# Modulation weights loaded in wider rows, and the first normalised activations made in one run: a diffusion step on one Trainium2 core

## The chip, the cores and the metric

The kernel runs on one core of a Trainium2 chip. The metric is the time of one execution on the device, in microseconds (us). The core has a matmul engine (TensorE; PE in rows, PEld for its weight loads), a vector engine (VectorE, DVE), a scalar engine (ScalarE, ACT), GpSimd (POOL) and SyncE (SP), which here only issues transfers. Tiles lie in SBUF (128 partitions); matmuls write into PSUM, eight banks of 512 fp32 columns.

## The reference

One layer of a hybrid backbone over 128 context and 256 latent tokens of width 1024, all in fp32. What matters here is its first part:

```python
def ada_mod(cond, w_mod, b_mod):
    m = jax.nn.silu(cond) @ w_mod + b_mod
    return m.reshape(cond.shape[0], N_MOD, 1, D_MODEL)
...
    h = rms_norm(x, norm1_g) * (1 + mod[:, 1]) + mod[:, 0]
    u = h @ w_in
...
    x = x + mod[:, 2] * (merged @ w_out)
    h2 = rms_norm(x, norm2_g) * (1 + mod[:, 4]) + mod[:, 3]
    x = x + mod[:, 5] * hier_moe(h2, ...)
```

Six modulation vectors of 1024 come out of a 1024 x 6144 matrix (25 MB), for two conditions (context and latent). Vector 0 (shift) and vector 1 (scale) are needed before the first projection; vectors 2 to 5 only later. Behind the projection stand attention, a Fourier branch, a gated convolution of width 31, a merge, and a mixture of 32 experts (100 MB of weights).

## The kernel before

All 384 tokens are kept transposed: features on partitions, tokens on the free axis. The order of the work on each engine is written out by hand.

**Weights.** SyncE loads weights into a ring of six slots of 1 MB (`raw`, L578), in the order of the list `SLOTS`; before it refills a slot it waits for the last use of what was in it (`mod_done` for a modulation slot, `w_lo` for others). A modulation slot holds 256 output columns of `w_mod` for all 1024 rows: each of 128 partitions takes eight runs of 256 columns, 1 KB each. The list starts with six modulation slots, `uf` (the Fourier group of `w_in`), two modulation slots, `uc` (convolution inputs). Slots 0 to 3 are the shift, 4 to 7 the scale, taken in turns (`MOD_FIRST` = 0, 4, 1, 5, 2, 6, 3, 7), so that a quarter of both is known after every two slots. The later sixteen stand between the slots of q, k and v.

**Modulation.** `mod_slot` (L1585) makes eight matmuls of 32 x 256: k-tiles 0 to 3 go to the four groups of 32 PSUM partitions, 4 to 7 add to them. `mod_row` copies the 128 x 256 to SBUF on ScalarE (L696). `mod_turn` (L1593) makes two matmuls of it with a small matrix `fold`, which adds the four groups and turns columns onto partitions. `mod_finish` on VectorE (L1054) adds `b_mod`; L1060 makes 1 + scale.

**h.** Two feature tiles (k) at a time, VectorE makes h from the normalised x (`h32`, L1075, context and latent tokens apart), ScalarE the high part (`h_hi`, L701), VectorE the low part (`h_lo`, L1080). Weights are split in the same way, `w_hi` on ScalarE (L525) and `w_lo` on VectorE (L535), three chunks ahead of TensorE; each product is three matmuls (L1548 to L1550). The `uf` projection is made by tokens (`token_chunk`: two chunks of 36 matmuls of 256 columns). Modulation slots 6 and 7 are computed in the middle of it.

**The window behind it.** A list `WINDOW` gives all engines the same order: chunks of uc, q, k, v (24 matmuls of 384 columns, or 36 of 256), behind each a modulation slot ahead of which the turn of the slot before stands; seven taps of the convolution on VectorE (L1139) per chunk; the Fourier steps. The first v chunk of the second half waits for `v_tok` (L1188), which VectorE copies behind its next low split. ScalarE's queue also issues the loads of the DFT tables (L726 to L728), `ck_tok` (L716) and `cv_tok` (L723).

## Time and profile before

| | |
|---|---|
| runs of the kernel before | 670.62, 669.6, 666.04 us; median 669.6 |
| the profiled execution | 668.43 us |
| its span (first to last instruction) | 665.9 us |
| mean granted TensorE clock | 0.975 |
| busy, share of the span | PE 92%, PEld 65%, DVE 48%, ACT 32%, POOL 3% |
| bytes from HBM | 161.46 MB, 246 GB/s over the span |

The span is what the rows below cut up; some 2.5 us of the execution lie outside it. PE's 92% is an average over stages: it says that the span can be shortened mainly where PE waits, or where PE's own work gets less.

### The profile page before, as it was taken

To read this page: it belongs to the slowest core of one execution; us is meant where nothing else is said; L and a number is where in the kernel's file an instruction comes from. 1 tells how busy PE (TensorE), PEld (TensorE's weight loads), DVE (VectorE), ACT (ScalarE), POOL (GpSimd) and SP (SyncE) were. 2 spreads that over 40 slices of the span, in tenths; PEclk is the share of its full clock that TensorE was granted. 3 is DMA by queue.
4 is the path that set the end of the run, shared out by engine and by line. 5 is a ranking of instruction groups with operands and counts; after the bars stand their busy time and mean duration, and the time that the engine had idled before them with its cause. 6 is when DMAs were issued, how large, how long until landed. Compare 5 with 4: busy or idle time off the path is not lost.

```text
span 665.9 us, 9405 instructions
## 1 busy us (share of the span) xinstructions
PE 615.0 (92%) x3566; PEld 432.0 (65%) x3566; DVE 321.6 (48%) x686; ACT 214.1 (32%) x418; POOL 22.6 (3%) x37
## 2 busy tenths in 40 slices
PE   2879999979999999999999999999999999997884
PEld 1668878978999999899988743444444443432242
DVE  1644266984857666264644725323333332341026
ACT  4523333313646455244432411212213121301123
POOL 1000006000000000000021100000000000000000
PEclk9989999989999999999999889999999999999888
DMA  9997779886207405535049949699999999999912
GB/s 302 340 313 254 247 264 322 272 250 185 84 1 209 117 1 146 171 127 190 1 132 321 304 157 357 247 331 367 367 386 348 367 367 384 350 368 367 376 66 95
DMA packets 152543, 164.11 MB, mean 246 GB/s; under 512 B 10404, under 2 KB 140856, under 8 KB 152504
## 3 DMA queue, kind: packets, MB, share of 16 engines
q1 hardware_dynamic: 147560, 161.18, 73.8%
q10 hardware_dynamic: 4944, 2.39, 1.3%
q8 instruction: 26, 0.43, 0.3%
q14 instruction: 13, 0.11, 0.1%
HBM read 161.46 MB, written 2.10 MB: 246 GB/s over the span
## 4 chain that ended last, share of the span: by engine, by line
PE 81%; DMA 7%; SPq 4%; DVE 4%; issue 2%; ACT 1%; ACTq 1%; DVEq 0%
PE ps L2024 16%; PE ps L1548 13%; PE ps L1550 12%; PE ps L1549 12%; PE ps L2048 8%; DMA raw<-w_in 3%; DMA raw<-w 3%; PE ps L1585 3%; SPq L578 2%; SPq L586 2%; DMA raw_o<-w 1%; PE ps L1995 1%; PE ps L2005 1%; PE ps L1996 1%; PE ps L1898 1%
## 5 line engine op out<-in xcount | busy, mean ns | idle before, releaser
L1548 PE MATMUL ps<-h_hi,w_hi 128*128 128x384 f32 x288 | 100.3, 348 | 0.3 <-DVE w_lo L535 0.3
L1550 PE MATMUL ps<-h_hi,w_lo 128*128 128x384 f32 x288 | 96.8, 336 | 0.0
L1549 PE MATMUL ps<-h_lo,w_hi 128*128 128x384 f32 x288 | 96.8, 336 | 0.0
L535 DVE TENSOR_TENSOR w_lo<-raw,w_hi 128x1024 fp32r<-128x1024 f32 (+1 forms) x66 | 71.2, 1091 | 30.3 <-ACT w_hi L525 29.6
L2024 PE MATMUL ps<-raw,xp 128*64 128x512 f32 x320 | 75.9, 612 | 2.9 <-DMA raw<-w 2.9
L525 ACT ACTIVATE w_hi<-raw 128x1024 fp32r<-128x1024 f32 (+1 forms) x66 | 61.6, 948 | 19.5 <-DMA raw<-w_in 16.8
L1548 PEld LDWEIGHTS ps<-h_hi,w_hi 128*128 128x128 f32 x288 | 54.3, 188 | 6.6 <-issue 4.5
L1549 PEld LDWEIGHTS ps<-h_lo,w_hi 128*128 128x128 f32 x288 | 54.3, 189 | 0.6 <-issue 0.5
L1550 PEld LDWEIGHTS ps<-h_hi,w_lo 128*128 128x128 f32 x288 | 54.1, 188 | 0.0
L2024 PEld LDWEIGHTS ps<-raw,xp 128*64 128x64 f32 x320 | 21.6, 139 | 42.2 <-issue 42.1
L1459 DVE SCALAR_TENSOR_TENSOR s_e<-th_e,ps 128x256 f32<-128x256 f32 x16 | 6.7, 418 | 70.3 <-ACT th_e L934 70.3
L1438 DVE SCALAR_TENSOR_TENSOR xT<-ps,modT,xT 128x128 f32<-128x128 f32 x80 | 28.0, 411 | 22.8 <-PE ps L2006 22.6
L1139 DVE SCALAR_TENSOR_TENSOR acc<-zpad,taps,acc 128x399 f32<-128x399 f32 x60 | 37.8, 697 | 0.0
L1473 DVE TENSOR_TENSOR y_lo<-ps,y_hi 128x1024 fp32r<-128x1024 f32 x15 | 18.4, 1225 | 40.0 <-ACT y_hi L951 40.0
L1548 PE MATMUL ps<-w_hi,h_hi 128*128 128x256 f32 x72 | 23.6, 327 | 8.8 <-DVE w_lo L535 6.3
L2024 PE MATMUL ps<-raw_o,xp 128*64 128x512 f32 x64 | 29.1, 598 | 1.9 <-DMA raw_h<-w 1.9
L2048 PE MATMUL ps<-raw_m,hdT 128*64 128x512 f32 x128 | 30.8, 625 | 0.0
L951 ACT ACTIVATE y_hi<-ps 128x1024 fp32r<-128x1024 f32 x15 | 15.4, 1024 | 46.0 <-PE ps L2048 46.0
L1585 PE MATMUL ps<-raw,condp 128*32 128x256 f32 x384 | 26.8, 398 | 0.0
L934 ACT ACTIVATE th_e<-ps 128x256 f32<-128x256 f32 x16 | 6.2, 384 | 58.9 <-PE ps L2024 58.9
L696 ACT ACTIVATE modrow<-ps 128x256 f32<-128x256 f32 x24 | 9.2, 383 | 46.7 <-PE ps L1585 46.7
L1548 PEld LDWEIGHTS ps<-w_hi,h_hi 128*128 128x128 f32 x72 | 15.7, 218 | 10.9 <-DVE w_lo L535 4.4
(354 smaller groups left out, 1125.6 us busy)
## 6 DMA issues: line engine op xcount, KB each, us to landing
raw<-w SPq DMA_DIRECT2D x80, 512.0 KB, 8.6
raw<-w_mod SPq DMA_DIRECT2D x24, 1024.0 KB, 9.1
raw_m<-w SPq DMA_DIRECT2D x16, 1024.0 KB, 10.8
raw<-w_in SPq DMA_DIRECT2D x28, 512.0 KB, 6.8
raw_o<-w SPq DMA_DIRECT2D x16, 512.0 KB, 9.3
raw<-w SPq DMA_DIRECT2D x8, 1024.0 KB, 9.7
raw<-w_in SPq DMA_DIRECT2D x7, 1024.0 KB, 9.1
raw<-w_out SPq DMA_DIRECT2D x4, 1024.0 KB, 6.2
```

What stands on the lines that cost most here:

```text
L525: act.activation(cut_chunk(w_hi, kind, i % SPLIT), raw_chunk(kind, s % RING, part), ACT.Copy).then_inc(hi_ready, 1)
L535: eng.tensor_tensor(cut_chunk(w_lo, kind, i % SPLIT), raw_chunk(kind, s % RING, part), cut_chunk(w_hi, kind, i % SPLIT).bitcast(F32), ALU. ...
L951: act.activation(y_hi[:], ps[:, 2:4, :].rearrange("p a n -> p (a n)"), ACT.Copy).then_inc(y_hi_ready, 1)
L1139: ins = dve.scalar_tensor_tensor(out=acc[:, a, :], in0=zpad[:, a, t:t + CO], scalar=taps[:, a, t:t + 1], in1=acc[:, a, :], op0=ALU.mult, o ...
L1438: dve.scalar_tensor_tensor(out=xT[:, k, a:b], in0=ps[:, bank, a:b], scalar=modT[:, 40 + k, which:which + 1], in1=xT[:, k, a:b], op0=ALU.mu ...
L1473: dve.tensor_tensor(y_lo[:], ps[:, 2:4, :].rearrange("p a n -> p (a n)"), y_hi[:].bitcast(F32), ALU.subtract).then_inc(y_ready, 1)
L1548: pe.matmul(out, a_hi, b_hi, start=start, stop=False)
L1549: pe.matmul(out, a_hi, b_lo, start=False, stop=False)
L1550: return pe.matmul(out, a_lo, b_hi, start=False, stop=stop)
L1585: ins = pe.matmul(out[q], condp[:, k, :], raw[:, s % RING, 256 * k:256 * k + 256], start=k < 4, stop=k >= 4)
L2024: ins = pe.matmul(ps[rows, p % 2, :], xp[:, k, x], moe_slot(BUF[s + e2])[:, w], start=k == 0, stop=k == KT - 1)
L2048: ins = pe.matmul(ps[rows, 2 + half, :], hdT[:, a, rows], moe_slot(BUF[s + e2])[:, w], start=a == 0, stop=a == 1)
```

## The change

It loads, per modulation slot, two k-tiles of all 1024 columns of one vector (two runs of 4 KB per partition) and not eight k-tiles of 256 columns. Four slots make a vector, one PSUM region of 128 x 256 collects it: group q of 32 partitions holds columns 256q to 256q+255. `mod_row` and `mod_turn` run once per vector (6 of each, before 24); the turn's two matmuls have 8 columns and use `ident`, and `fold` goes. Slots 0 to 7 come before `uf`. All eight tiles of h are then made in one run: even tiles of `h32` on VectorE, odd tiles on ScalarE (`act_h32`), with the first two weight splits in between. TensorE makes the `uf` projection in one piece behind it. The tables, `ck_tok` and `cv_tok` move to SyncE's queue.

```diff
-SLOTS = [("mod", j) for j in MOD_FIRST[:6]] + [("uf", 0)] + [("mod", j) for j in MOD_FIRST[6:]]
+N_VEC, VEC_SLOTS = 6, 4
+MOD_EARLY = 2 * VEC_SLOTS
+SLOTS = [("mod", j) for j in range(MOD_EARLY)] + [("uf", 0)]
...
-                return [(full, w_mod_v[:, :, 256 * j:256 * j + 256])]
+                v, i = j // VEC_SLOTS, j % VEC_SLOTS
+                return [(raw[:, r, :].rearrange("p (k c) -> p k c", k=2), w_mod_v[:, 2 * i:2 * i + 2, D * v:D * v + D])]
...
+                if (kind, j) == ("uc", 0):
+                    sp.wait_ge(xn_out, KT)
...
+                if (kind, j) == ("uc", 1):
+                    sp.dma_start(ck_tok[:], cache_k[0, 0].rearrange("h n d -> n h d")).then_inc(ck_in, 16)
+                if (kind, j) == ("k", 0):
+                    sp.dma_start(cv_tok[:], cache_v[0, 0].rearrange("h n d -> n h d")).then_inc(cv_in, 16)
...
+            def act_h32(k):
+                act.wait_ge(scale_ready, 1)
+                for a, b, which in SEG:
+                    ins = act.activation(h32[:, k, a:b], h32[:, k, a:b], ACT.Identity, scale=scale1[:, k, which:which + 1],
+                                         bias=modT[:, k, which:which + 1])
+                link(ins)
...
+            mod_row(0)
+            mod_row(1)
+            for k in range(0, KT, 2):
+                act_h32(k + 1)
+                high_h(k)
+                if k % 4 == 0:
+                    split_to(k // 4 + 1)
+                high_h(k + 1)
...
-                elif what == "mod":
-                    mod_row(n)
+                elif what == "mod" and n % VEC_SLOTS == VEC_SLOTS - 1:
+                    mod_row(n // VEC_SLOTS)
...
+            dve.wait_ge(mod_turned, 2)
+            mod_finish(KT, KT, 3, 0)
+            norm_scale(scale1[:], KT, KT, V_N1)
+            dve.tensor_copy(stats[:, 1, 7:8], eps_t[:]).then_inc(scale_ready, 1)
+            for k in range(0, KT, 2):
+                for a, b, which in SEG:
+                    ins = dve.tensor_scalar(h32[:, k, a:b], h32[:, k, a:b], scale1[:, k, which:which + 1],
+                                            modT[:, k, which:which + 1], ALU.mult, ALU.add)
+                ins.then_inc(h32_ready, 1)
+                if k >= 2:
+                    low_h(k - 1)
+                low_h(k)
+                if k % 4 == 0:
+                    split_to(k // 4 + 1)
+            low_h(KT - 1)
...
-                for k in range(KT):
-                    q = slice(32 * (k % 4), 32 * (k % 4) + 32)
-                    ins = pe.matmul(out[q], condp[:, k, :], raw[:, s % RING, 256 * k:256 * k + 256], start=k < 4, stop=k >= 4)
+                for k in range(2):
+                    for q in range(4):
+                        ins = pe.matmul(out[32 * q:32 * q + 32], condp[:, 2 * i + k, :],
+                                        raw[:, s % RING, D * k + 256 * q:D * k + 256 * q + 256],
+                                        start=i == 0 and k == 0, stop=i == VEC_SLOTS - 1 and k == 1)
...
                 elif what == "mod":
-                    if n > MOD_LATER[0]:
-                        mod_turn(n - 1)
+                    if n > MOD_EARLY and n % VEC_SLOTS == 0:
+                        mod_turn(n // VEC_SLOTS - 1)
                     mod_slot(n)
```

On TensorE, between the last turn of x (L1615) and the `uf` projection (L1548 and on), this stands before; `raw,condp` is a modulation slot, `fold,modrow` a turn, `xn_tok` the transposes of the normalised x:

```order
L1593 MATMUL ps<-fold,modrow 128x2 x2
L1585 MATMUL ps<-raw,condp 32x256 x8
L1600 MATMUL ps<-ident,xn_tok 128x128 x3
L1585 MATMUL ps<-raw,condp 32x256 x8
L1600 MATMUL ps<-ident,xn_tok 128x128 x3
L1593 MATMUL ps<-fold,modrow 128x2 x2
L1585 MATMUL ps<-raw,condp 32x256 x8
L1593 MATMUL ps<-fold,modrow 128x2 x2
L1585 MATMUL ps<-raw,condp 32x256 x8
L1593 MATMUL ps<-fold,modrow 128x2 x2
L1585 MATMUL ps<-raw,condp 32x256 x8
L1593 MATMUL ps<-fold,modrow 128x2 x4
```

And at the same place now:

```order
L1592 MATMUL ps<-raw,condp 32x256 x8
L1609 MATMUL ps<-ident,xn_tok 128x128 x3
L1592 MATMUL ps<-raw,condp 32x256 x8
L1609 MATMUL ps<-ident,xn_tok 128x128 x3
L1592 MATMUL ps<-raw,condp 32x256 x16
L1601 MATMUL ps<-ident,modrow 128x4x2 x2
L1592 MATMUL ps<-raw,condp 32x256 x24
L1601 MATMUL ps<-ident,modrow 128x4x2 x2
L1554 MATMUL ps<-w_hi,h_hi 128x256
```

All eight early slots now stand ahead of the projection, with two turns; before, five stood in this stretch with a turn for each, and two of the eight stood inside the projection.

On SyncE, from the first weight load on, this is the order before:

```order
L578 DMA raw<-w_mod 128x8x256 x6
L578 DMA raw<-w_in 128x8x256
L578 DMA raw<-w_mod 128x8x256 x2
L578 DMA raw<-w_in 128x8x128 x2
L578 DMA raw<-w_mod 128x8x256
L578 DMA raw<-w_in 128x8x128 x2
L578 DMA raw<-w_mod 128x8x256 x2
L578 DMA raw<-w_in 128x8x256
```

And this is it now:

```order
L574 DMA raw<-w_mod 128x2x1024 x8
L574 DMA raw<-w_in 128x8x256
L574 DMA raw<-w_in 128x8x128 x2
L578 DMA lat_w<-dft_lat 128x512 x2
L579 DMA ctx_w<-dft_ctx 128x256
L580 DMA feat_w<-dft_feat 128x256
L574 DMA raw<-w_mod 128x2x1024
L574 DMA raw<-w_in 128x8x128 x2
L582 DMA ck_tok<-cache_k 128x8x64
L574 DMA raw<-w_mod 128x2x1024 x2
```

The eight early modulation loads are together, `uf` is ninth and no longer seventh, and the tables follow the first half of `uc`.

On ScalarE, from the sixth copy of a modulation slot on, this stands before (`h_97` is `h32`):

```order
L696 ACTIVATE modrow<-ps 128x256
L701 ACTIVATE h_hi<-h_97 128x384 x2
L696 ACTIVATE modrow<-ps 128x256
L723 DMA cv_tok<-cache_v 128x8x64
L726 DMA lat_w<-dft_lat 128x512 x2
L727 DMA ctx_w<-dft_ctx 128x256
L728 DMA feat_w<-dft_feat 128x256
L701 ACTIVATE h_hi<-h_97 128x384 x2
L525 ACTIVATE w_hi<-raw 128x1024 x4
```

And behind the copies of the first two vectors now (`h_96` is `h32`):

```order
L702 ACTIVATE modrow<-ps 128x256 x2
L707 ACTIVATE h_96<-h_96,modT,scale_69 128x128
L707 ACTIVATE h_96<-h_96,modT,scale_69 128x256
L714 ACTIVATE h_hi<-h_96 128x384
L521 ACTIVATE w_hi<-raw 128x1024
L714 ACTIVATE h_hi<-h_96 128x384
L707 ACTIVATE h_96<-h_96,modT,scale_69 128x128
L707 ACTIVATE h_96<-h_96,modT,scale_69 128x256
```

The transfers that stood between the last two pairs of `h_hi` are gone from this queue, and ScalarE makes every second tile of h itself.

## Rows read from the trace of the kernel before

**Rows 1.** Page, chain that ended last: share of the span by engine

```profile
PE 81%; DMA 7%; SPq 4%; DVE 4%; issue 2%; ACT 1%; ACTq 1%; DVEq 0%
```

**Rows 2.** Windows: stretch, its length, busy us (instructions) per engine, clock, DMA share, GB/s

```profile
35.00:40.00 5.00, 5.00 (x36) 4.04 (x35) 0.81 (x3) 0.27 (x1) 0.00 (x0) 0.61 1.12 300
80.00:90.00 10.00, 8.34 (x67) 7.50 (x60) 2.77 (x6) 5.91 (x9) 0.00 (x0) 1.00 0.90 291
140.00:150.00 10.00, 6.08 (x43) 6.06 (x39) 7.52 (x11) 2.27 (x3) 0.00 (x0) 0.83 0.72 213
440.00:500.00 60.00, 59.69 (x275) 25.89 (x273) 20.95 (x38) 13.50 (x23) 0.00 (x0) 1.00 1.07 369
```

**Rows 3.** Timeline, TensorE, 31 to 53 us: start, us, [idle before <-releaser]

```profile
31.27 0.61 PE L1593 MATMUL ps<-fold,modrow 128*128 128x2 f32 x4 [1.29 <-ACT modrow L696]
34.26 0.55 PE L1548 MATMUL ps<-w_hi,h_hi 128*128 128x256 f32 x1 [2.38 <-DVE w_lo L535]
...
38.36 1.29 PE L1585 MATMUL ps<-raw,condp 128*32 128x256 f32 x16
39.59 0.38 PE L1548 MATMUL ps<-w_hi,h_hi 128*128 128x256 f32 x1
...
42.27 1.07 PE L1585 MATMUL ps<-raw,condp 128*32 128x256 f32 x16
...
48.63 0.39 PE L1548 MATMUL ps<-w_hi,h_hi 128*128 128x256 f32 x1 [2.49 <-DVE h_lo L1080]
...
52.27 0.46 PE L1548 MATMUL ps<-h_hi,w_hi 128*128 128x384 f32 x1
```

**Rows 4.** Timeline, the other engines and queues, 23 to 48 us

```profile
23.13 4.82 SPq L578 DMA_DIRECT2D raw<-w_mod  x2
...
31.68 2.00 ACT L525 ACTIVATE w_hi<-raw 128x1024 fp32r<-128x1024 f32 x2 [0.47 <-DMA raw<-w_in]
...
43.85 1.99 ACTq L726 DMA_DIRECT2D lat_w<-dft_lat  x2
...
44.99 0.36 DVE L1054 TENSOR_TENSOR modT<-ps,vec_t 128x4 f32<-128x4 f32 x2 [2.27 <-PE ps L1593]
...
45.64 1.25 DVE L1075 TENSOR_SCALAR h<-h,scale,modT 128x128 f32<-128x128 f32 x4
...
47.46 0.94 ACT L701 ACTIVATE h_hi<-h 128x384 fp32r<-128x384 f32 x2 [3.67 <-DVE h L1075]
```

**Rows 5.** Windows, DMA in the expert stage (columns as in rows 2)

```profile
456.00:458.00 2.00, 2.00 (x17) 1.41 (x17) 1.09 (x1) 1.58 (x4) 0.00 (x0) 1.00 1.02 406
466.00:468.00 2.00, 2.00 (x11) 0.49 (x9) 1.11 (x4) 0.39 (x1) 0.00 (x0) 1.00 1.10 350
```

**Rows 6.** Groups of instructions, 0 to 140 us: busy, mean ns of one | idle before

```profile
L535 DVE TENSOR_TENSOR w_lo<-raw,w_hi 128x1024 fp32r<-128x1024 f32 x18 | 21.8, 1220 | 18.4 <-ACT w_hi L525 18.4
L525 ACT ACTIVATE w_hi<-raw 128x1024 fp32r<-128x1024 f32 x18 | 18.7, 1053 | 11.8 <-DMA raw<-w_in 10.4 <-PE ps L1550 1.3
...
L696 ACT ACTIVATE modrow<-ps 128x256 f32<-128x256 f32 x20 | 7.7, 383 | 34.4 <-PE ps L1585 34.4
...
L1080 DVE TENSOR_TENSOR h_lo<-h,h_hi 128x384 fp32r<-128x384 f32 x8 | 4.3, 557 | 5.9 <-ACT h_hi L701 5.9
L701 ACT ACTIVATE h_hi<-h 128x384 fp32r<-128x384 f32 x8 | 4.0, 519 | 5.3 <-DVE h L1075 5.2
```

**Rows 7.** Chain of waits, 110 to 165 us: start, us, what; one turn of a slot

```profile
115.22 0.34 PE ps L1593 x4
```

**Rows 8.** Timeline, the wait of TensorE in the window of q, k and v

```profile
106.25 1.23 DVE L535 TENSOR_TENSOR w_lo<-raw,w_hi 128x1024 fp32r<-128x1024 f32 x1 [6.01 <-ACT w_hi L525]
...
141.78 1.23 DVE L535 TENSOR_TENSOR w_lo<-raw,w_hi 128x1024 fp32r<-128x1024 f32 x1 [0.75 <-ACT w_hi L525]
142.92 0.95 DVE L1188 COPY v_tok<-ps 128x768 f32<-128x768 f32 x1
...
143.97 0.36 PE L1548 MATMUL ps<-w_hi,h_hi 128*128 128x256 f32 x1 [3.92 <-DVE w_lo L535]
```

More of the change, by code:

```diff
@@ L231, in build @@
         condp = R.tile("condp", [P, KT, 32])
-        fold = R.tile("fold", [P, 2])
         raw_g = Region(R.at, 4 * SLOT).tile("raw_g", [P, SLOT])
@@ L713, in _ @@
                 act.activation(xT[:, k, :], ps[:, 6 + k % 2, 0:N], ACT.Copy).then_inc(x_ready, 1)
-                if k == 3:
-                    mod_row(0)
-            act.dma_start(ck_tok[:], cache_k[0, 0].rearrange("h n d -> n h d")).then_inc(ck_in, 16)
-            for n in range(1, 8):
-                mod_row(n)
-                if n in (3, 4, 6):
-                    high_h((3, 4, 6).index(n))
-                if n == 5:
-                    split_to(2)
-            act.dma_start(cv_tok[:], cache_v[0, 0].rearrange("h n d -> n h d")).then_inc(cv_in, 16)
-            act.wait_ge(xn_out, KT)
-            for a in range(2):
-                act.dma_start(lat_w[:, a, :], dft_lat[P * a:P * a + P, :]).then_inc(dft_in, 16)
-            act.dma_start(ctx_w[:], dft_ctx).then_inc(dft_in, 16)
-            act.dma_start(feat_w[:].rearrange("p a c -> p (a c)"), dft_feat).then_inc(dft_in, 16)
-            high_h(3)
+            mod_row(0)
[6 more added lines that the diff above has]
+                high_h(k + 1)
             def exp_unit(u):
@@ L1061, in norm_scale, with low_h @@
                                               op0=ALU.add, op1=ALU.mult))
-            for p in range(KT // 2):
-                if p >= 2:
-                    split_to(p - 1)
-                dve.wait_ge(mod_turned, 2 * p + 2)
-                mod_finish(2 * p, 2, 2 + p % 2, 0)
-                mod_finish(8 + 2 * p, 2, 2 + p % 2, 0)
-                dve.tensor_copy(stats[:, 1, 7:8], eps_t[:]).then_inc(mod_read, 1)
-                norm_scale(scale1[:, 2 * p:2 * p + 2, :], 8 + 2 * p, 2, V_N1 + 2 * p)
-                if p == 0:
-                    dve.wait_ge(xn_out, KT)
-                for k in (2 * p, 2 * p + 1):
-                    for a, b, which in SEG:
-                        ins = dve.tensor_scalar(h32[:, k, a:b], h32[:, k, a:b], scale1[:, k, which:which + 1],
-                                                modT[:, k, which:which + 1], ALU.mult, ALU.add)
-                    ins.then_inc(h32_ready, 1)
-                for k in (2 * p, 2 * p + 1):
-                    dve.wait_ge(h_hi_ready, k + 1)
-                    dve.tensor_tensor(h_lo[:, k, :], h32[:, k, :], h_hi[:, k, :].bitcast(F32), ALU.subtract)\
-                        .then_inc(h_ready, 1)
+            def low_h(k):
+                dve.wait_ge(h_hi_ready, k + 1)
+                dve.tensor_tensor(h_lo[:, k, :], h32[:, k, :], h_hi[:, k, :].bitcast(F32), ALU.subtract).then_inc(h_ready, 1)
+            dve.wait_ge(mod_turned, 1)
+            mod_finish(0, KT, 2, 0)
+            dve.wait_ge(xn_out, KT)
+            dve.wait_ge(mod_turned, 2)
[13 more added lines that the diff above has]
+            low_h(KT - 1)
             split_to(4)
@@ L1622, in _ @@
                     xn_turn(k - 2)
-            mod_turn(0)
-            for n in range(1, 6):
+            for n in range(1, MOD_EARLY):
                 mod_slot(n)
@@ L1777, in _ @@
                     if n == 0:
-                        mod_turn(23)
+                        mod_turn(N_VEC - 1)
                 elif what == "pv":
```

100 lines of the change are left out of this document (44 added, 56 removed).

## The prediction, made before the changed kernel was run

> **What bounds the kernel now.** I read the chain of waits first, by engine: it lies on TensorE for 81% and on DMA for 7% [rows 1]. So a saving counts where TensorE waits or where its own instructions go; the table of windows says where that is. In the stretches that the change touches TensorE is not busy throughout in two: 1.7 us of 80 to 90 us and 3.9 us of 140 to 150 us are idle [rows 2]. Before 53 us TensorE's timeline shows two more waits: 2.4 us up to 34.26, for the first split weights, and 2.5 us up to 48.63, for the last part of h [rows 3]. From 52.27, the first `uc` matmul, to the end of the window TensorE is in line with the chain except for those two waits. In the expert stage DMA is full (share 1.07 at 369 GB/s) and TensorE nearly so [rows 2]; its loads are released by TensorE's progress, so I take it that this stage starts earlier by what is won ahead of it, and neither gains nor loses itself.
>
> I count against the profiled execution, 668.4 us (span 665.9). It lies 1.2 us under the median of the runs, 669.6, and inside their 666.0 to 670.6. A measurement of this kernel can tell about 1% from no change, 6.7 us.
>
> **Part 1, the loads.** A modulation slot of 1 MB (1.049 million bytes) came in 1 KB rows and now comes in 4 KB rows. The expert stage has both kinds in one stream: stretches at 350 GB/s, where the weights come in 1 KB rows, and at 406 GB/s, where the second expert matrix comes in 4 KB rows [rows 5]. A slot then takes 2.58 us and not 3.00, 0.42 less. Behind seven slots' worth of weights ScalarE starts the first split at 31.7, released by the `uf` load, the seventh in the queue [rows 4]. In the new order the seventh is modulation slot 6, and six slots ahead of it and itself are cheaper by 7 x 0.42 = 2.9; `ck_tok`, 256 KB, shared that stretch from ScalarE's queue and now comes later, 0.7. So slot 6 lands at 28.1, slot 7 at 30.7, and `uf`, still in 1 KB rows, at 33.7. SyncE can issue the eighth load when the second slot has been computed, as it did at 23.1 for the slot after `uf` [rows 4]; that is ahead of its turn. Bounds: 350 GB/s for all rows puts slot 7 at 34.0; slots 6 and 7 cannot be computed much ahead of 30, as TensorE reaches them behind its earlier ones.
>
> The Trainium skill's page "DMA: Bandwidth & Descriptors" (section "Specifications") speaks against this part: it says that transfers reach line rate from 512 B on, and that the HBM side limits a core to about 358 GB/s. The trace disagrees on the second, 406 GB/s over two microseconds [rows 5]. By the rule a slot would save under 0.1 us, and the outcome is near that of rival B.
>
> **Part 2, from slot 7 to h.** Slot 7 costs 1.07 us on TensorE, as the slot at 42.27 did [rows 3], its copy 0.38 [rows 6], the turn 0.61 as at 31.27 [rows 3], VectorE's small operations 0.65, the distance from 44.99 to 45.64 [rows 4]. So 30.7 + 2.7 = 33.4 is when h can start, all eight tiles at once. Durations for the run: h of one tile 0.63 on VectorE (four instructions in 1.25 [rows 4]); on ScalarE, whose instruction of this kind the trace lacks, an estimate of 0.66 for two instructions of 128 and 256 columns, from the copies of 256 and 384 columns at 0.38 and 0.52 [rows 6]; bounds 0.5 and 1.3, which over four tiles move the end by -0.6 to +2.6. The copies to `h_hi` take 0.52 each, `h_lo` 0.56, a weight split 1.05 on ScalarE and 1.22 on VectorE [rows 6]. Laid out in program order:
> - ScalarE: tile 1 to 34.1, `h_hi` 0 to 34.6, split of `uf` to 35.6. VectorE's low split then ends at 36.9, where TensorE starts (before: 34.26).
> - VectorE in sum: four tiles 2.5, eight `h_lo` 4.5, two low splits 2.4, and about 1.6 of waits at hand-overs; the last `h_lo` at 44.4 (before: 48.63, where ScalarE's `h_hi` came 0.6 us behind the end of h at 46.9, since the table loads issued from 43.85 on stood in its queue [rows 4]).
>
> **Part 3, the first projection.** 72 matmuls. From 34.26 to 38.36 the first 18 took 0.22 us each, at a granted clock of 0.61 over 35 to 40 [rows 2, 3], that is a good part at 1.2 GHz; from 39.59 to 42.27 the next 18 and a turn of 0.34 give 0.13 each, at 2.4 GHz. TensorE will have waited 4 us ahead of 36.9, so I take the same slow 4.5 us: 20 matmuls at 0.22, then 52 at 0.125, 6.5 us. End and first `uc` matmul: 36.9 + 4.5 + 6.5 = 47.9, against 52.27: **4.4 us** gained. Bounds: all slow, 36.9 + 15.8 = 52.7, a loss of 0.4; none slow, then the last h decides, 44.4 and nine matmuls, 45.5, a gain of 6.8. The `uc` splits follow behind the last h on both engines (VectorE's first at about 46), so they hide under the projection; its data, tenth in the queue, lands before 40.
>
> **Part 4, the turns.** Of sixteen turns in and behind the window four are left, twelve go, at 0.34 us of TensorE's path each [rows 7]; eight columns in place of two I price the same, as the four passes of a turn take their time whatever little they move (bounds: 0.34 to 0.5 for each of the four, under 0.7 us in all). Three lie ahead of the wait at 87, which ScalarE's gate and the slot before it set: **1.0**. Six lie between it and the wait that ends at 143.97. This one is VectorE's: from 106.25 to 141.78 no row of its timeline has an idle time, then comes 0.75 for ScalarE, then the low split, the copy of v and TensorE [rows 8]. So TensorE's six turns only lengthen its wait, and VectorE's queue decides. That queue is restarted at 106.25 by a weight load (6.0 us idle [rows 8]) issued behind one modulation slot, now 0.42 shorter; and the 0.75 at its end goes, as the load behind it is released by TensorE, which is 6 x 0.34 = 2.0 earlier. Sum **1.2**, bounds 0 and 2.0. Three turns lie behind it, on TensorE's path: **1.0**.
>
> Hidden at no cost: eighteen copies less on ScalarE, idle there in most windows; `ck_tok` and the tables in SyncE's queue, since `uf` and half of `uc` are issued ahead of them and loads run far ahead of use until 60 us. The wait for `xn_out` on SyncE is over when it is reached (its copies end at about 26); if it were not, the slots behind it would stand in the queue. `cv_tok` stands ahead of two modulation slots used 10 us later.
>
> **Sum.** 4.4 + 1.0 + 1.2 + 1.0 = 7.6 us; 668.4 - 7.6 = 660.8, so 661. The bounds added up give 1.6 and 10.8.
>
> **Rivals.**
> - B, wider rows move no faster. Slot 7 lands at 34.0, 3.3 later, and the 0.4 in part 4 goes: 7.6 - 3.7 = 3.9, 664.5. For it: 1 KB rows keep the DMA share at 1.10, which looks full. Against: 406 at a share of 1.02 [rows 5].
> - C, the late wait is set by the load and not by VectorE (all six turns count, 2.0 for 1.2), and TensorE keeps its clock, 45.5 for 47.9: 7.6 + 0.8 + 2.4 = 10.8, 657.6. Against the first half: VectorE's full queue; for the second: TensorE is busy until just ahead of the wait.
> - D, the change does not do what it says: TensorE reaches the experts earlier but their weights do not, as DMA is full there [rows 2]. Only about 1 us stays, 667.4. Against: SyncE's waits in that stage are for TensorE and GpSimd, which start earlier too.
> - E, slower, by the clock. h comes in pieces, TensorE works in bursts and stays at 1.2 GHz through the projection and `uc`: 72 at 0.22 end at 52.7, 4.8 behind the forecast; the 48 `uc` matmuls, each 1.5 times as wide, go from 0.17 to an estimate of 0.32, 7.0 more: 668.4 - 7.6 + 11.8 = 672.6. It makes the kernel slower once some 80 of these 120 matmuls run slow. For it: 20 ran slow behind 2.4 us of waiting [rows 3]. Against: the supply of h is ahead of slow matmuls, so there are no pauses among them.
>
> **How the numbers follow.** Forecast 0.60, B 0.14, C 0.13, D 0.08, E 0.05. The range 656.5 to 666.5 holds the forecast with its bounds, B and C, and leaves out D, E and a little of C's far side, about 0.18. Against 669.6, faster by over 1% means under 662.9: C, most of the forecast (0.50) and a little of B, 0.65 together; slower by over 1% would need an E still larger than its price: 0.04; 0.31 within 1%.
>
> **What would show it.** The eight modulation loads at 400 GB/s or more, slot 7's copy on ScalarE at 31 to 33 us, the first `uf` matmul near 37, the first `uc` matmul near 48, at a low clock only up to about 42; the wait in the window longer than 3.92 us though it ends 6 to 7 us earlier, VectorE without idle time ahead of it; twelve turns gone. A `uc` matmul behind 51, a wait for `w_lo` ahead of it, or an expert stage that begins earlier and does not end earlier would make the prediction wrong.

## The result, and the profile after

The changed kernel takes 657.95 us (median; 656.40 to 659.82) beside 668.38 for the kernel before in the same comparison, a ratio of 0.985, interval 0.981 to 0.989. It is faster by more than 1%; the forecast was 661.0, the range 656.5 to 666.5. The profiled execution took 659.8 us, its span is 658.0, against 668.4 and 665.9. It is the longest of its four, while the one of the kernel before lies at its median; so the positions below show 7.9 us of gain where the medians show 10.4.

First the positions of single instructions on TensorE, each read from a timeline (us from the span's start; the lead is before minus after):

| Place on TensorE | before | after | lead | forecast |
|---|---|---|---|---|
| first `uc` matmul | 52.27 | 49.10 | 3.2 | 4.4 |
| wait at 87 us ends (`ck_tok` turned) | 87.60 | 83.52 | 4.1 | 5.4 |
| late wait ends (`v` chunk) | 143.97 | 138.84 | 5.1 | 6.6 |
| turn of the last vector | 161.94 | 156.00 | 5.9 | 7.6 |
| last matmul of attention (`ptc`) | 271.96 | 267.27 | 4.7 | 7.6 |
| first router matmul (`lgT`) | 364.55 | 360.84 | 3.7 | 7.6 |
| first gate matmul of an expert (L2024) | 387.54 | 385.25 | 2.3 | 7.6 |
| last group of `w2` matmuls begins (L2048) | 639.81 | 632.64 | 7.2 | 7.6 |
| end of the span | 665.9 | 658.0 | 7.9 | 7.6 |

The end of this execution fits the forecast of 7.6 us almost exactly, and the way there does not: part of the lead is missing early, 3.6 us of it melt away between 162 and 388, in code that the change does not touch, and 4.9 come back in the expert stage, which it does not touch either. The rest of this document is about these three.

Windows of the kernel after (columns as in [rows 2]):

```profile
12.00:32.00 20.00, 16.74 (x181) 10.05 (x181) 6.89 (x13) 5.42 (x13) 0.00 (x0) 0.96 1.04 394
35.00:40.00 5.00, 2.27 (x10) 2.31 (x11) 4.13 (x9) 4.33 (x10) 0.00 (x0) 0.50 1.05 379
40.00:45.00 5.00, 5.00 (x29) 5.00 (x29) 4.17 (x8) 4.35 (x8) 0.00 (x0) 0.61 1.12 291
140.00:150.00 10.00, 10.00 (x74) 8.69 (x73) 4.19 (x7) 1.19 (x2) 0.00 (x0) 0.86 0.51 143
440.00:500.00 60.00, 59.71 (x275) 25.82 (x275) 21.86 (x40) 13.44 (x24) 0.00 (x0) 1.00 1.07 380
```

Three readings. The early loads move 394 GB/s. TensorE stays at a granted clock of 0.50, its 1.2 GHz level, through all of 35 to 40 and a good part of 40 to 45; before it was low twice for a shorter time, 0.61 over 35 to 40 [rows 2] and 0.57 over 49 to 53, behind the wait that ends at 48.63 [rows 3], and 1.00 between the two. And 440 to 500 shows 380 GB/s at the same DMA share, 1.07, at which before had 369 [rows 2].

TensorE's timeline of the kernel after, where slot 7 lands and the projection begins and ends its slow part:

```profile
29.86 1.61 PE L1592 MATMUL ps<-raw,condp 128*32 128x256 f32 x16 [1.64 <-DMA raw<-w_mod]
31.96 1.02 PE L1601 MATMUL ps<-ident,modrow 128*128 128x8 f32 x4 [0.48 <-ACT modrow L702]
37.73 0.55 PE L1554 MATMUL ps<-w_hi,h_hi 128*128 128x256 f32 x1 [4.74 <-DVE w_lo L531]
...
43.63 0.41 PE L1554 MATMUL ps<-w_hi,h_hi 128*128 128x256 f32 x1
43.84 0.32 PE L1555 MATMUL ps<-w_lo,h_hi 128*128 128x256 f32 x1
43.99 0.28 PE L1556 MATMUL ps<-w_hi,h_lo 128*128 128x256 f32 x1
```

Slot 7 takes 1.61 us where a slot took 1.07 [rows 3], its turn 1.02 for 0.61: the low clock was already there, behind a wait of 1.64 us. The matmuls start 0.21 us apart up to 43.84 and 0.12 after it. The other engines, from slot 7 to the first low split and in the late wait:

```profile
31.52 0.38 ACT L702 ACTIVATE modrow<-ps 128x256 f32<-128x256 f32 x1 [6.46 <-PE ps L1592]
33.72 0.98 ACT L707 ACTIVATE h<-h,modT,scale 128x128 f32<-128x128 f32 x2 [1.82 <-DVE stats L1076]
...
101.00 2.18 DVE L531 TENSOR_TENSOR w_lo<-raw,w_hi 128x1024 fp32r<-128x1024 f32 x1 [5.50 <-ACT w_hi L521]
103.10 8.27 DVE L1145 SCALAR_TENSOR_TENSOR acc<-zpad,taps,acc 128x399 f32<-128x399 f32 x7
...
132.84 3.89 DVE L1145 SCALAR_TENSOR_TENSOR acc<-zpad,taps,acc 128x399 f32<-128x399 f32 x7
136.66 1.21 DVE L531 TENSOR_TENSOR w_lo<-raw,w_hi 128x1024 fp32r<-128x1024 f32 x1
137.79 0.94 DVE L1194 COPY v_tok<-ps 128x768 f32<-128x768 f32 x1
...
138.84 0.55 PE L1554 MATMUL ps<-w_hi,h_hi 128*128 128x256 f32 x1 [4.49 <-DVE w_lo L531]
```

`act_h32` takes 0.98 us a tile. In the late wait VectorE has no idle time behind 101.00 any more; the 0.75 of [rows 8] is gone, and TensorE waits 4.49 for 3.92.

### The profile page after: what moved, and what is told of

Same layout as the page of the kernel before. It is cut to its first block, busy times and chain, and to the rows that moved or that the text cites. A ratio compares the mean times of both kernels' runs of the same rounds, so it can differ in the third digit from the quotient of the medians.

```text
span 658.0 us, 9194 instructions
## 1 busy us (share of the span) xinstructions
PE 611.4 (93%) x3494; PEld 425.6 (65%) x3494; DVE 318.4 (48%) x665; ACT 211.0 (32%) x408; POOL 22.5 (3%) x37
## 4 chain that ended last, share of the span: by engine, by line
PE 80%; DVE 10%; DMA 5%; ACT 2%; issue 1%; SPq 1%; ACTq 0%; DVEq 0%
PE ps L2024 18%; PE ps L1554 12%; PE ps L1556 11%; PE ps L1555 11%; PE ps L2048 8%; DVE acc L1145 4%; PE ps L1592 2%; DVE w_lo L531 2%; PE ps L2005 1%; PE ps L1995 1%; DMA raw<-w_in 1%; DMA raw<-w 1%; PE ps L1996 1%; DMA raw<-w_mod 1%; DMA x_tok<-x_sample 1%
## 5 line engine op out<-in xcount | busy, mean ns | idle before, releaser
L2024 PE MATMUL ps<-raw,xp 128*64 128x512 f32 x320 | 75.7, 611 | 2.4 <-DMA raw<-w 2.4
L2024 PEld LDWEIGHTS ps<-raw,xp 128*64 128x64 f32 x320 | 21.6, 139 | 41.5 <-issue 41.5
L1444 DVE SCALAR_TENSOR_TENSOR xT<-ps,modT,xT 128x128 f32<-128x128 f32 x80 | 28.0, 411 | 22.0 <-PE ps L2006 21.9
L1554 PE MATMUL ps<-w_hi,h_hi 128*128 128x256 f32 x72 | 23.2, 322 | 9.2 <-DVE w_lo L531 9.2
L2048 PE MATMUL ps<-raw_m,hdT 128*64 128x512 f32 x128 | 30.1, 613 | 0.0
L2024 PE MATMUL ps<-raw_o,xp 128*64 128x512 f32 x64 | 29.2, 598 | 0.0
L1555 PE MATMUL ps<-w_lo,h_hi 128*128 128x256 f32 x72 | 22.3, 310 | 0.0
```

The lines of the kernel that those rows point to most:

```text
L1444: dve.scalar_tensor_tensor(out=xT[:, k, a:b], in0=ps[:, bank, a:b], scalar=modT[:, 40 + k, which:which + 1], in1=xT[:, k, a:b], op0=ALU.mu ...
L1554: pe.matmul(out, a_hi, b_hi, start=start, stop=False)
L1555: pe.matmul(out, a_hi, b_lo, start=False, stop=False)
L2024: ins = pe.matmul(ps[rows, p % 2, :], xp[:, k, x], moe_slot(BUF[s + e2])[:, w], start=k == 0, stop=k == KT - 1)
L2048: ins = pe.matmul(ps[rows, 2 + half, :], hdT[:, a, rows], moe_slot(BUF[s + e2])[:, w], start=a == 0, stop=a == 1)
```

## The experiments

All ratios are to the kernel before, run beside each kernel on the same chip. "Length" of the expert stage is always from the first gate matmul (L2024) to the start of the last group of `w2` matmuls (L2048); the lengths in the expectations, 257 to 264 us, run to the first L2153 matmul, some 10 us later.

### The kernel before once more (e1_before_again)

> The kernel before, unchanged, executed and profiled again. The question is the expert stage, which took 263.1 us from its first L2024 matmul to its first L2153 matmul in the kernel before (387.5 to 650.6) and 257.6 us in the kernel after (385.2 to 642.8), though the change touches no line of it. Theory: this stage's length belongs to the execution (how fast memory answers), so this run gives a length that differs from 263 by some us, or at least times of this kernel that spread over 660 to 671. Rival: it belongs to the change, and this run gives 262 to 264 again and 666 to 671 us. The stages ahead of 280 us come out as before within 0.3 us in either case.

Ten runs gave 665.7 to 670.6 us, ratio 1.001 (0.998 to 1.004). The positions up to 365 us are those of before within 0.1 us, except in the early part (first `uc` matmul at 51.42 for 52.27, the same at 87.56). The expert stage is 251.5 us long (before 252.3) and again slower than in the kernel after (247.4):

```profile
12.00:32.00 20.00, 17.29 (x168) 12.40 (x168) 12.38 (x32) 9.66 (x22) 0.00 (x0) 1.00 1.11 341
440.00:500.00 60.00, 59.72 (x276) 25.71 (x276) 21.86 (x40) 13.15 (x24) 0.00 (x0) 1.00 1.07 370
```

So my theory, that this length belongs to the execution, fell: two executions of this kernel agree within 0.8 us, and the length belongs to the program. By then every kernel built on the one after showed 375 to 381 GB/s there, and I looked for what such different kernels share.

### Row width alone (e2_narrow)

```diff
-                return [(raw[:, r, :].rearrange("p (k c) -> p k c", k=2), w_mod_v[:, 2 * i:2 * i + 2, D * v:D * v + D])]
+                return [(raw[:, r, :].rearrange("p (k c) -> p k c", k=2)[:, :, c:c + 256],
+                         w_mod_v[:, 2 * i:2 * i + 2, D * v + c:D * v + c + 256]) for c in range(0, D, 256)]
```

> The kernel after, but each modulation slot of 1 MB comes in four DMAs of 1 KB rows in place of one of 4 KB rows. Theory (part 1 of the prediction): the eight early slots cost 0.42 us more each; slot 7 lands about 3.3 us later (33.2 for 29.9), the first uc matmul comes at about 52.4 for 49.1, the late wait ends about 3.5 later, and the time is about 3 us above the kernel after. Rival (B, rows of 1 KB are as fast): slot 7 lands within 0.5 us of 29.9 and the time is that of the kernel after, 658. Second rival: the wider rows also make the expert stage faster (fewer descriptors in the queue ahead); then its 257.6 us go back to about 263.

```profile
12.00:32.00 20.00, 15.54 (x164) 9.97 (x164) 6.89 (x13) 5.57 (x12) 0.00 (x0) 0.99 1.10 349
440.00:500.00 60.00, 59.71 (x275) 25.89 (x273) 21.86 (x40) 13.86 (x24) 0.00 (x0) 1.00 1.06 375
```

Slot 7 starts at 33.42 for 29.86, the first `uc` matmul at 51.96, the late wait ends at 143.41. 662.87 us, ratio 0.993 (0.990 to 0.996). Rival B falls: the width is worth 3.6 us on slot 7. Most of the change's gain goes without it: at the last turn (160.67) e2_narrow is 1.3 us ahead of the kernel before, the kernel after 5.9. The expert stage keeps its new speed, 247.1 us, so the rows are not its cause.

### Turns inside and behind the window (e4_mid, e5_out)

```diff
+                    if n in (13, 14, 15, 17, 18, 19):
+                        for _ in range(4):
+                            pe.matmul(ps[:, 4, 400:408], ident[:], ident[:, 0:8], start=True, stop=True)
```

e5_out has (21, 22, 23) and range(8) there.

> The kernel after with twelve turns' worth of matmuls put back: two dummy turns (four matmuls of eight columns) ahead of each of the modulation slots 13, 14, 15, 17, 18 and 19, that is between the wait at 83.5 and the late wait, 12 x 0.34 = 4.1 us of TensorE. Theory: the late wait (4.49 us, set by VectorE's queue) takes them in: it shrinks to under 1 us and the chain behind it (L1700 at 146.1) moves by 0 to 0.5 us. Rival (C of the prediction: TensorE or the loads that it releases set that wait): L1700 comes 3 to 4.1 us later.

> The kernel after with the same amount put in behind the late wait: four dummy turns (eight matmuls of eight columns) ahead of each of the modulation slots 21, 22 and 23, 4.1 us of TensorE. Theory: TensorE is the path there, so the turn at 156.0 comes 3.5 to 4.1 us later, and so does the start of the expert stage. Rival (ScalarE's and VectorE's normalisation behind the convolution sets the path there): under 1 us. How much of it is left at the end of the kernel shows what an earlier start is worth in the expert stage: all of it if that stage keeps its own length, little if its loads run at the pace of memory and were not waiting.

What the dummies cost is read from start to start, as a row's length overlaps its neighbours. Here is one place in e4_mid, then the same place in e5_out, which has no dummies there, and one of e5_out's own:

```profile
92.25 0.34 PE L1556 MATMUL ps<-h_hi,w_lo 128*128 128x384 f32 x1
92.42 0.95 PE L1738 MATMUL ps<-ident 128*128 128x8 f32 x8
93.31 1.07 PE L1592 MATMUL ps<-raw,condp 128*32 128x256 f32 x16
```

```profile
91.61 0.34 PE L1556 MATMUL ps<-h_hi,w_lo 128*128 128x384 f32 x1
91.87 1.07 PE L1592 MATMUL ps<-raw,condp 128*32 128x256 f32 x16
...
143.60 1.85 PE L1738 MATMUL ps<-ident 128*128 128x8 f32 x16
145.38 1.07 PE L1592 MATMUL ps<-raw,condp 128*32 128x256 f32 x16
```

With two dummy turns ahead of it the modulation slot starts 1.06 us behind the last matmul of its chunk, without them 0.26. That is 0.8 for two, so e4_mid put in 4.7 us at its six places; four dummies put in 1.7, so e5_out put in 5.0 at its three.

In e5_out the way from the late wait to the last turn took 23.2 us for 17.2: all of it counts, with 1.0 more (the clock was 0.91 over 150 to 162, in the kernel after 1.00). The way from the last turn to the last matmul of attention then took 114.3 us for 111.3, at a clock of 0.67 over 160 to 170 (after: 1.00). The length of its expert stage, 245.9, lies among those of the other kernels built on the one after (245.3 to 247.4), so nothing shows that this stage regains a later start. In e4_mid the way from the wait at 82 to the end of the late wait took 58.9 us for 55.3: 3.6 of 4.7 came through. VectorE shows why, with two idle times that the kernel after lacks:

```profile
131.89 0.69 DVE L1201 COPY k_out<-ps 128x512 f32<-128x512 f32 x1 [1.09 <-PE ps L1752]
...
138.66 1.23 DVE L531 TENSOR_TENSOR w_lo<-raw,w_hi 128x1024 fp32r<-128x1024 f32 x1 [2.26 <-ACT w_hi L521]
```

VectorE's queue takes in about 1 us of turns; beyond that VectorE itself waits, for TensorE's k and for a load that TensorE's progress releases. The six turns that the change removed are 2.0 us, and the lead grew by 1.0 between the two waits: neither the forecast, by which VectorE alone decides, nor rival C, by which all six turns count, is the whole truth here.

### TensorE kept busy ahead of the projection (f4_busy)

```diff
+            def keep_busy(n):
+                for _ in range(n):
+                    pe.matmul(ps[:, 7, 256:384], ident[:], ident[:], start=True, stop=True)
...
+                if n >= 6:
+                    pe.wait_ge(x_ready, KT)
+                    keep_busy(8 if n == 6 else 2)
...
             mod_turn(1)
+            keep_busy(18)
```

> The kernel after with dummy matmuls of 128 columns on TensorE where it waited ahead of the first projection: eight behind slot 6, two behind slot 7 and eighteen behind the second turn, into an unused part of a PSUM bank. Theory (the low clock from 30.2 to 43.8 us is what made the early part miss its forecast: it gained 3.2 us where 4.4 were forecast): the clock stays at 2.4 GHz, slot 7 and its turn take 1.07 and 0.61 us for 1.61 and 1.02, the projection's 72 matmuls go at 0.12 us until the last h decides, and the first uc matmul comes at 45 to 46.5 for 49.1; the time is 2 to 3.5 us under the kernel after, if the chain behind it hands it on. Rival (VectorE's h_lo and low splits are the pace, not the clock): the first uc matmul stays at 48 to 49. Second rival: the late wait takes the gain in, as VectorE's queue there is restarted by a load: a first uc matmul 3 us earlier and L1700 under 1 us earlier.

```profile
28.83 2.05 PE L1634 MATMUL ps<-ident 128*128 128x128 f32 x16
30.82 1.07 PE L1592 MATMUL ps<-raw,condp 128*32 128x256 f32 x16
...
37.74 0.36 PE L1554 MATMUL ps<-w_hi,h_hi 128*128 128x256 f32 x1 [0.62 <-DVE w_lo L531]
```

The granted clock is 1.00 in every window from 25 to 60, and matmuls are 0.12 apart. But the first eight dummies held slot 7 until 30.82, 1 us behind its start in the kernel after, and then VectorE's second low split was waited for (0.55), so the first `uc` matmul came at 47.19 and not at the 45 to 46.5 of the theory. That is 1.9 earlier than in the profiled execution of the kernel after, and no earlier than in three other executions of the same early code, which kept the clock over slot 7 by themselves: e4_mid, e5_out and f1_fold_in have slot 7 at 29.5 to 29.7 in 1.07 us, the first `uf` matmul at 36.5 to 36.7 and the first `uc` matmul at 47.52, 46.89 and 47.34, though they too begin the projection at 0.50. So the low clock that was there from slot 7 on cost the profiled execution about 2 us beside them, and the theory holds for it, not for the kernel as such. Ratio 0.979 (0.976 to 0.983), beside 0.985 for the kernel after: the intervals overlap.

### Tables back on ScalarE's queue (e3_tables)

```diff
+            act.dma_start(ck_tok[:], cache_k[0, 0].rearrange("h n d -> n h d")).then_inc(ck_in, 16)
             mod_row(0)
             mod_row(1)
             for k in range(0, KT, 2):
+                if k == 6:
+                    act.dma_start(cv_tok[:], cache_v[0, 0].rearrange("h n d -> n h d")).then_inc(cv_in, 16)
+                    act.wait_ge(xn_out, KT)
+                    for a in range(2):
+                        act.dma_start(lat_w[:, a, :], dft_lat[P * a:P * a + P, :]).then_inc(dft_in, 16)
+                    act.dma_start(ctx_w[:], dft_ctx).then_inc(dft_in, 16)
+                    act.dma_start(feat_w[:].rearrange("p a c -> p (a c)"), dft_feat).then_inc(dft_in, 16)
```

> The kernel after with the loads of ck_tok, cv_tok and the tables back on ScalarE's queue: ck_tok ahead of the first copy of a modulation row, cv_tok and the four table loads ahead of the last two tiles of h, where the kernel before had them. Theory (prediction: the stall that they made in the kernel before was 0.6 us behind the end of h, and on SyncE they cost nothing): the last two h_hi come 0.5 to 1.5 us later and so does the first uc matmul; ck_tok shares the stretch of the early loads again and puts slot 7 up to 0.7 later; 0 to 2 us of the time. Rival 1 (SyncE's queue pays for them, as the weights behind them are issued later): the time falls by 0.5 to 1.5 us. Rival 2 (five issues hold ScalarE for about 0.6 us each with h behind them): the first uc matmul comes 3 us later.

```profile
39.95 0.39 ACTq L722 DMA_DIRECT2D cv_tok<-cache_v  x1
40.38 1.98 ACTq L725 DMA_DIRECT2D lat_w<-dft_lat  x2
42.40 1.87 ACTq L726 DMA_DIRECT2D ctx_w<-dft_ctx  x1
44.30 0.76 ACTq L727 DMA_DIRECT2D feat_w<-dft_feat  x1
45.10 0.99 ACT L697 ACTIVATE h<-h,modT,scale 128x128 f32<-128x128 f32 x2 [3.29 <-issue]
```

The same lines are gone from SyncE's queue. The issues hold ScalarE's queue for 5.0 us, the last tile of h waits 3.29 for them, TensorE 1.09 for the last `h_lo`, and the first `uc` matmul comes at 49.53. e4_mid, which had the same granted clocks up to 45 us, has it at 47.52, and the wait at 82 to 84 is 2.1 later too. So the move of these loads is worth 2 us in the new order, in two parts. Ahead of the table issues 1.2 are there already, at the first `uf` matmul (37.66 for 36.45): slot 7 starts 0.8 later, as expected of `ck_tok` in the stretch of the early loads, and its turn runs at the low clock (1.02 us for 0.61). The other 0.8 come behind the issues. In the time it does not show: 657.89, ratio 0.986 (0.983 to 0.990).

In the order of before, an earlier first `uc` matmul is hardly handed on. f2_fold_away (below) has it at 49.64, 2.6 earlier than before, and its wait at 87 ends only 0.5 earlier, as TensorE waits 1.72 us for the last table in between:

```profile
55.82 0.67 PE L1760 MATMUL ps<-ctx_w,u_tok 128*128 128x256 f32 x2 [1.72 <-DMA feat_w<-dft_feat]
```

The kernel after and e3_tables have no such wait; which part of the change removes it was not tried.

### The 32 bytes of `fold` (f1_fold_in, f2_fold_away)

What the fast expert stages share is a list of addresses. The change removes `fold`, 8 bytes in a place of 32, so all SBUF buffers behind it move down by 32. Of the fourteen buffers that take expert weights, five (`raw_q`, `raw_p`, `raw_h` and both halves of `raw_o`) started 32 bytes past a multiple of 512 before and start on one after; eight, the early ring and `raw_m`, stay at 128 past a multiple of 256; `raw_g` goes from 128 to 96 past one.

f1_fold_in, against the kernel after:

```diff
+        fold = R.tile("fold", [P, 2])
         raw_g = Region(R.at, 4 * SLOT).tile("raw_g", [P, SLOT])
```

f2_fold_away, against the kernel before (`rt` has columns that nothing uses; `mod_turn` reads them too):

```diff
-        fold = R.tile("fold", [P, 2])
...
-            dve.tensor_reduce(fold[:], ident[:].rearrange("p (q c) -> p c q", q=4)[:, 0:2, :], axis=AX, op=ALU.add)\
+            dve.tensor_reduce(rt[:, 0, 8:10], ident[:].rearrange("p (q c) -> p c q", q=4)[:, 0:2, :], axis=AX, op=ALU.add)\
```

> The kernel after with one line back: the unused 8-byte buffer fold stands where it stood, which moves every SBUF buffer behind it up by 32 bytes, to the addresses of the kernel before. Four of the buffers that take expert weights (raw_q, raw_p, raw_h and raw_o with its two halves) then start at 32 bytes past a multiple of 512, in place of a multiple of 512. No instruction is added. The expert stage took 263.1 and about 263 us in two traces of the kernel before, and runs at 375 to 381 GB/s in place of 363 to 370 in every kernel built on the one after. Theory (the start addresses of the buffers set the rate of the loads into them): the expert stage falls back to 365 to 370 GB/s and takes 261 to 264 us, the loads into raw_q, raw_p and raw_h take 9 us and more again in place of 7.4 to 8.3, and the time is 4 to 6 us above the kernel after, 662 to 664. Rival (the queue that the tables and caches are loaded on, or the shape of the earlier loads, leaves the memory in another state): 375 to 381 GB/s as in the kernel after, 658.

> The kernel before with one thing changed: fold lies in unused columns of the tile rt and no longer has a place of its own, so that every buffer behind it moves down by 32 bytes, to the addresses of the kernel after. Loads, copies, turns and queues are those of the kernel before. Theory of the addresses: the expert stage takes 257 to 259 us at 375 to 381 GB/s, and the time is 4 to 6 us under the kernel before: 661 to 664 beside 667. Rival: as the kernel before, 263 us and 667.

One window of each, f1_fold_in first:

```profile
440.00:500.00 60.00, 59.55 (x277) 25.37 (x276) 21.38 (x40) 12.93 (x23) 0.00 (x0) 1.00 1.07 369
```

```profile
440.00:500.00 60.00, 59.71 (x277) 25.96 (x275) 21.86 (x40) 13.88 (x24) 0.00 (x0) 1.00 1.06 374
```

Loads into the moved buffers, median from issue to landing, in f1_fold_in:

```profile
raw_q<-w SPq DMA_DIRECT2D x8, 512.0 KB, 9.3
raw_p<-w SPq DMA_DIRECT2D x8, 512.0 KB, 9.2
raw_h<-w SPq DMA_DIRECT2D x8, 512.0 KB, 8.6
```

In the kernel after these are 8.0, 8.3 and 7.4. The rate and the length of the expert stage follow the addresses: 251.8 us in f1_fold_in with the new code at the old addresses, 247.9 in f2_fold_away with the old code at the new ones. That is shown by a trace of each kernel, from both sides; how much of it each of the moved buffers does was not tried. The times do not follow as neatly: f2_fold_away has 0.989 (0.986 to 0.991), f1_fold_in 0.981 (0.979 to 0.984), 658.0 us where 662 to 664 was expected, no slower than the kernel after. Three things blur it. f1_fold_in's profiled execution had the clock over slot 7 (its last turn comes 2.2 us earlier than in the kernel after) and between router and experts (2.5 us less). And the shift takes back elsewhere: with the new addresses the way from the last turn to the first router matmul is 2.2 us longer (111.3 + 93.6 in the kernels after, e2, e4, f2, f4 and e3; 110.1 + 92.6 in before, e1 and f1). TensorE's groups show it, from 163 to 350 us, in f1_fold_in and in the kernel after (mean ns of one):

```profile
L1557 PE MATMUL ps<-h_hi,w_lo 128*128 128x384 f32 x176 | 59.2, 336 | 0.0
L1556 PE MATMUL ps<-h_lo,w_hi 128*128 128x384 f32 x176 | 59.1, 336 | 0.0
```

```profile
L1556 PE MATMUL ps<-h_hi,w_lo 128*128 128x384 f32 x181 | 61.1, 338 | 0.0
L1555 PE MATMUL ps<-h_lo,w_hi 128*128 128x384 f32 x180 | 60.7, 337 | 0.0
```

1 to 2 ns each, in the same products. Which buffer's address does that was not tried. For f1_fold_in that makes 2.2 + 2.5 + 2.1 less 4.4 in the expert stage, 2.4 of the 2.5 us by which its span is shorter than that of the kernel after. So the traces show what the addresses do to each stage; what they do to the whole time, nothing by f1_fold_in and 1.1% by f2_fold_away, stays open.

### All buffers on multiples of 256 (f3_aligned, f5_aligned_before)

```diff
-        base = (nc.sbuf_base + 31) // 32 * 32
+        base = (nc.sbuf_base + 255) // 256 * 256
...
+        R.at = (R.at + 255) // 256 * 256
         raw_g = Region(R.at, 4 * SLOT).tile("raw_g", [P, SLOT])
...
+        R.at = (R.at + 255) // 256 * 256
         start_h = R.at
```

> The kernel after with all buffers of the loads at multiples of 256 bytes: the first buffer starts at 1280 in place of 1152, and there is padding ahead of raw_g and ahead of h_hi. The ring of early loads and six of the fourteen expert buffers, so far at 128 past such a multiple, and raw_g at 96 past one, are moved by it; the rest were there. Theory, of multiples of 256: loads into every buffer gain what those into raw_q, raw_p and raw_h gained (about 1.2 of 9 us), so the early loads pass 400 GB/s, slot 7 lands up to 1 us earlier than 29.9, and the expert stage gets shorter by up to 8 us more, until TensorE is its bound: 648 to 655 us. Rival, of multiples of 64: 128 past a multiple of 256 was as good, and only raw_g gains: 657 to 658.

> The kernel before with the same alignment as f3_aligned (first buffer at 1280, raw_g and h_hi at multiples of 256 bytes) and nothing else. Theory: what the alignment gives is independent of the change, so the expert stage takes 239 to 240 us from its first gate matmul to its last w2 matmul, as in f3_aligned, for 252, the attention stage stays as it was, and what is left between this kernel and f3_aligned is the change alone: the turn of the last modulation vector comes 8 to 9 us later than 153.0, and the time is 1.2% above f3_aligned, 650 to 654 where before is 668. Rival (the alignment only counts because the change's wide rows fill the queue): above 660.

f3_aligned takes 644.0 us, below the 648 to 655 expected, ratio 0.959 (0.956 to 0.962); f5_aligned_before 650.4, ratio 0.975 (0.972 to 0.978). Windows of f3_aligned, then of f5_aligned_before:

```profile
12.00:32.00 20.00, 16.37 (x184) 10.28 (x184) 7.26 (x16) 5.71 (x13) 0.00 (x0) 1.00 1.04 402
440.00:500.00 60.00, 59.71 (x275) 26.08 (x277) 21.86 (x40) 13.88 (x24) 0.00 (x0) 1.00 1.07 397
```

```profile
12.00:32.00 20.00, 17.48 (x168) 12.60 (x168) 12.35 (x32) 9.81 (x23) 0.00 (x0) 1.00 1.10 381
440.00:500.00 60.00, 59.69 (x275) 25.76 (x275) 21.85 (x40) 13.40 (x24) 0.00 (x0) 1.00 1.07 397
```

The expert stage is 239.5 and 238.7 us long, 8 shorter than in the kernel after and 13 shorter than before, and the 2.2 us of the attention stage are back (110.2 + 92.6). 128 bytes past a multiple of 256 was not good enough. The early loads of 4 KB rows rise from 394 to 402 GB/s, those of 1 KB rows from 341 to 381. With the ring at its old place the wider rows gain 45 GB/s over the narrow ones (e2_narrow 349, kernel after 394), on multiples of 256 they gain 21: about half of the gain is a price of the old addresses. The Trainium skill, "DMA: Bandwidth & Descriptors" (section "How a descriptor splits into AXI transactions"), says that a descriptor is cut into transactions of 256 bytes, and that one which starts off a multiple of 256 begins with a transaction from the boundary below. An estimate by it: 5 transactions for 4 in a row of 1 KB, 17 for 16 in one of 4 KB. The traces agree in direction and order, +12% and +2%, of the 12 some 9 by the ring itself (f2_fold_away, whose ring lies where that of before does, has 350). What the section describes is reads; here the written side moved, and no run shows that this is the mechanism. The change alone, on aligned buffers, is the step from f5_aligned_before to f3_aligned: 650.4 to 644.0 us, 1.0%, or 1.6% by the ratios, which come from two comparisons. Their spans differ by 6.3 us; the last turn comes 6.8 us earlier, where 8 to 9 was expected.

### VectorE's queue and the clock on top (f6_masks, f7_all)

```diff
             pool.wait_ge(bias_in, 32)
+            pool.wait_ge(conv_step, 2 * CK)
```

> f3_aligned with GpSimd's four mask selects moved behind the convolution's taps (GpSimd waits for the last of the 62 taps). In f3_aligned seven taps beside the selects take 8.27 us in place of 3.89 and the weight split beside them 2.43 in place of 1.21, and VectorE has no idle time from there to the late wait. Theory (VectorE's queue sets the late wait): 5.6 us of VectorE's queue go, the wait of 4.92 on TensorE shrinks to what the loads allow, that is by 1 to 4 us, and L1702's first normalisation matmul, at 143.05, comes 1 to 4 us earlier; 640 to 643. Rival (the loads that TensorE's progress releases set the wait, as e4_mid, where 4.1 us of added turns moved it by 3.6, makes likely): under 0.5 us, and VectorE has an idle time of 3 us and more ahead of the last split instead. The selects then stand beside other VectorE work behind the wait, which could cost up to 1 us.

> f6_masks with dummy matmuls that keep TensorE busy ahead of the first projection, fewer than in f4_busy, whose eight behind slot 6 ran 1.1 us past the landing of slot 7: five behind slot 6, one behind slot 7 and fourteen behind the second turn. Theory: slot 7 starts at 29.3 as in f3_aligned and all matmuls of the projection run at 2.4 GHz; the first uc matmul comes at 45 to 46 for 46.68, so 0.5 to 1.5 us earlier than in f6_masks; the time is equal to that of f6_masks within its noise. Rival: the dummies end late again, and the first uc matmul comes at 46.7 or later.

VectorE's idle times in f6_masks between 96 and 135 us, all of them:

```profile
98.32 1.23 DVE L533 TENSOR_TENSOR w_lo<-raw,w_hi 128x1024 fp32r<-128x1024 f32 x1 [5.04 <-ACT w_hi L523]
...
118.38 1.23 DVE L533 TENSOR_TENSOR w_lo<-raw,w_hi 128x1024 fp32r<-128x1024 f32 x1 [0.17 <-ACT w_hi L523]
...
126.19 0.69 DVE L1204 COPY k_out<-ps 128x512 f32<-128x512 f32 x1 [1.63 <-PE ps L1752]
...
133.02 1.23 DVE L533 TENSOR_TENSOR w_lo<-raw,w_hi 128x1024 fp32r<-128x1024 f32 x1 [2.32 <-ACT w_hi L523]
```

With GpSimd's selects out of the way the split at the restart takes 1.23 for 2.43 and the seven taps behind it 3.90 for 8.27. Of the 5.6 us, 1.5 arrive at TensorE (its wait 3.40 for 4.92, from the wait at 81 to there 53.9 us for 55.4); the rest turns into VectorE's own waits for k and for the load. That is inside the theory's 1 to 4, at its low end, and the idle time of the rival is there too. The times are 644.20 (0.967, 0.961 to 0.973) and 644.47 (0.967, 0.964 to 0.971), against 644.03 for f3_aligned in a comparison where the kernel before took 670.9 and not 667.6: no gain that can be measured. In f7_all the clock is 1.00 through the projection and the first `uc` matmul comes at 46.45 for 47.15; slot 7 starts at 30.05, still 0.6 late. The alignment is what beats both kernels; the two edits on top of it are not needed.

## Why the prediction was right, and where it was not

- Part 1, loads: right. Slot 7's start was forecast for 30.7 and came at 29.86, with 394 GB/s; e2_narrow prices the width at 3.6 us, rival B's 3.7. The Trainium skill's page "DMA: Bandwidth & Descriptors" (section "Specifications") has full rate from 512 B on, by which the width would do nothing, and a limit of about 358 GB/s for a core. The traces disagree with both: 349 and 394 GB/s by the width alone, as the prediction took it, and 381 and 402 on aligned buffers.
- Part 2, h: h started at 33.6 (33.4), and the last `h_lo` ended at 44.99 (44.4). Mis-sized: `act_h32`, 0.98 us a tile and not 0.66, inside the bounds given. The tables in ScalarE's queue were read as 0.6 us before; in the new order they would have cost 0.8, and with `ck_tok` and the clock 2.0 (e3_tables).
- Part 3, clock: the term that missed in the profiled execution, 3.2 gained and not 4.4. The low clock began ahead of slot 7, which the estimate had put at full clock, and lasted 6.1 us into the projection and not 4.5. In three other executions of the same code the first `uc` matmul came at 46.9 to 47.5, that is 0.4 to 1.0 ahead of the forecast's 47.9.
- Part 4, turns: 0.9, 1.0 and 0.8 for 1.0, 1.2 and 1.0. The price of a turn was right: with one ahead of it a slot starts 0.61 us behind its chunk, without one 0.27, with two columns before as with eight now. For the late wait the working was too simple: VectorE's restart came 1.2 earlier in place of 0.4 and the 0.75 went, but the split at the restart fell beside GpSimd's selects and took 0.95 longer. And VectorE was not alone: its queue is longer than TensorE's own way there by only 1.1 to 1.5 us (e4_mid, f6_masks).
- "This stage starts earlier by what is won ahead of it, and neither gains nor loses itself" is the step that failed. It gained 4.9 us, and the attention stage ahead of it, which the sum took as unchanged, lost 2.2. Both belong to the removal of an 8-byte buffer (f1_fold_in, f2_fold_away), which the prediction named nowhere. A further 1.4 was lost between router and experts, where the clock was lower (0.86, before 0.91). That stretch varies with the execution: it takes 21.9 to 22.0 us where the granted clock is 1.00 over it (e1_before_again, f1_fold_in, f7_all) and 23.9 to 24.4 where it is 0.86 to 0.88 (the kernel after, e2_narrow, e3_tables, f5_aligned_before).
- The sum: 5.9 up to the last turn, less 2.2, less 1.4, and 4.9 and 0.7 from the experts on, is 7.9 of the span; the forecast was 7.6. The closeness is in part luck: gains and losses that the prediction did not have nearly cancel, and with the clock of f1_fold_in, whose last turn comes at 153.83, the first term is 8.1. Then the time lies under the forecast, as the median does (657.95 for 661.0, a gain of 10.4 us for 7.6). Rivals D and E did not happen; of C, the half on the load is half true.
